# ScalarE copies two turned slices ahead of the fourth square and the root, at the end of each request

## The chip, the core and the metric

The kernel runs on one core of a Trainium2 chip. The metric is the device time of one execution in microseconds (us); lower is better. The core has five engines that matter here, each with its own instruction queue: TensorE (PE, with its weight loads as PEld), VectorE (DVE), ScalarE (ACT), GpSimd (POOL) and SyncE (SP, which here only issues transfers). Engines wait for one another on semaphores. An instruction whose semaphore has not come holds up everything behind it in its engine's queue.

## The reference

One encoder layer runs on two requests, a prompt of 1024 tokens and a sample of 512, with 1024 channels. What matters for the change is the end of the first half of the layer: the new residual, its RMS norm, and the router of the experts.

```python
x = x + mix @ w_out[l]                                   # the residual, SEQ x 1024
xn = rmsnorm(x, norm2_g[l])                              # x * rsqrt(mean(x*x) + eps) * g
aff = softmax(xn @ w_router)                             # 16 experts, over experts
gate, idx = top_k(aff.T, C)                              # C = 2*SEQ/16 tokens for each expert
xe = xn[idx]                                             # the experts' inputs are gathered from xn
```

## The kernel before

The program runs five stages one after the other: mixer(0), gating(0) for the prompt, mixer(1), gating(1) for the sample, and then the 16 experts on the tokens of both. Each stage is a block of its own: no engine starts the next one until all have ended the last one.

A gating stage works in chunks of 512 tokens: the prompt has two (numbered R = 0 and 1), the sample one (R = 2). In a chunk, steps t = 0 to 31 load and split a piece of weights each and multiply with it. Steps 24 to 27 and 28 to 31 are the two halves of the output projection (512 channels each). At step 27 and at step 31 `residual` on VectorE adds the four products (128 tokens each, i = 0 to 3) to `xres`, the residual.

Behind a chunk's last step comes its `route`, whose parts are numbered with t = 0 to 12. For a chunk that is not its request's last one, these are woven into the matrix work of the next chunk. For the last chunk of a request ("late" in the diff) nothing is left to weave them into, and they run alone, in this order:

- ScalarE, t = 0 and 1: `square` of the four tiles of `xres`, with the row sum into `stat`. Each square waits for the residual of its tile.
- VectorE, t = 2, `inverse`: a small `tensor_scalar` that waits for all four squares, then, behind ScalarE's `root` (Sqrt), a `reciprocal`.
- TensorE, `turn(R, k)`, k = 0 to 7: each k turns (transposes) one slice of 128 channels of `xres`, in four transposes of 128 x 128, into PSUM bank 6 for even k and bank 7 for odd k. `turned` copies it into `xn2T`: ScalarE the even k (L1373), VectorE the odd ones (L1465). Turn k waits for the copy of turn k-2, since it writes the same bank. The early half, k = 0 to 3, lies in the first half of the channels; in a last chunk it is turned and copied at steps 29 and 30. The late half, k = 4 to 7, waits for the last residual and runs at t = 5 (4 and 5) and t = 6 (6 and 7).
- t = 7, ScalarE: `scaled(R, 0)`, the first tile of the normed rows, which waits for the reciprocal. POOL multiplies each scaled tile by the norm's weights and issues two stores, `resid` and `normed`.
- t = 8: `logits` on TensorE, 64 small products (L1277) from all eight slices of `xn2T`, then ScalarE's copy; t = 10: turned logits, softmax on VectorE with the factor from `stat`, ScalarE's Exp (`exps`), and behind it on ScalarE `scaled` for tiles 1 to 3; t = 12: the affinities are turned and VectorE keeps them. In the sample's stage VectorE then picks the top tokens of the sample's experts (eight rounds of three instructions) and writes gates and indices.

The order on each engine is the order in which the program was written; nothing reorders it.

Of the kernel before, what the change touches and what calls it, by code (L numbers as in the profile page):

```python
# [179 lines left out]
def encoder(nc, x, rel_bias, norm1_g, w_in, w_attn_br, w_four_br, w_gate, b_gate, w_out, norm2_g,  # L180
            w_router, w_eg, w_eu, w_ed, final_g, identity, one_hot, pos_prompt, pos_sample, chan, y):
    ctx = ExitStack()
    with ctx:
# [926 lines left out]
        def gating(s):  # L1110
            base, n = SEQS[s]
            nch = n // CH
            chunk0 = sum(SEQS[r][1] // CH for r in range(s))
# [7 lines left out]
            def part_free(q):  # L1121

                done = sum(1 for r in range(q + 1) if by_act(r) == by_act(q))
                return (m_sig if by_act(q) else m_gat), done
# [19 lines left out]
            def out_part(nb, i):  # L1144
                return 4 * STEPS + 4 * nb + i
# [14 lines left out]
            with nc.Block() as block:  # L1160
# [167 lines left out]
                def _(act):  # L1328
# [25 lines left out]
                    def scaled(R, i):  # L1354
                        if i == 0:
                            act.wait_ge(r_rstd, R + 1)
                            if R:
                                act.wait_ge(r_st, 32 * 4 * R)
                        act.activation(xn2[s][:, i, :], xres[s][:, i, :], ACT.Copy, scale=stat[:, 44 + i:45 + i]).then_inc(r_xs, 1)

                    def square(R, i):
                        act.wait_ge(*part_free(R * PARTS + out_part(1, i)))
                        if R or i:
                            act.wait_ge(r_ssq, 4 * R + i)
                        act.activation(junk2[s][:, :], xres[s][:, i, :], ACT.Square, accum_out=stat[:, 32 + i:33 + i]).then_inc(r_ssq, 1)

                    def root(R):
                        act.wait_ge(r_var, R + 1)
                        act.activation(stat[:, 40:44], stat[:, 36:40], ACT.Sqrt).then_inc(r_std, 1)

                    def turned(R, k):
                        act.wait_ge(r_T, KT * R + k + 1)
                        act.activation(xn2T[s][:, k, :], ps[:, 6, :], ACT.Copy).then_inc(r_TevA, 1)  # L1373

                    def logits(R):
                        act.wait_ge(r_lg, R + 1)
                        act.activation(lgT[s][:, :], ps[:, 6, 0:P], ACT.Copy).then_inc(r_lgev, 1)

                    def exps(R):
                        act.wait_ge(r_sm, 6 * R + 3)  # L1380
                        act.activation(ex[s][:, :, :], ex[s][:, :, :], ACT.Exp).then_inc(r_exp, 1)

                    def route(R, t):
                        if t < 2:
                            square(R, 2 * t)
                            square(R, 2 * t + 1)
                        if t == 2:
                            root(R)
                        if 3 <= t <= 6 and not (R == chunk0 + nch - 1 and t < 5):
                            turned(R, 2 * (t - 3))  # L1390
                        if t == 7:
                            scaled(R, 0)
                        if t == 8:
                            logits(R)
                        if t == 10:
                            exps(R)
                            for i in range(1, 4):
                                scaled(R, i)
# [5 lines left out]
                    for c in range(nch):  # L1404
                        for t in range(PIECES):
                            high(c * PIECES + t + 2)
                            if t < 3 * STEPS and t % 3 < 2:
                                sigmoid(c, t)
                            if 3 <= t <= 3 * STEPS and t % 3 == 0:
                                mix_high(c, t // 3 - 1)  # L1410
                            if c + 1 < nch and 3 * STEPS + 2 <= t < 3 * STEPS + 6:
                                cut_branches(c + 1, t - 3 * STEPS - 2)
                            if c:
                                route(chunk0 + c - 1, t)
                            if c == nch - 1 and t in (3 * STEPS + 5, 3 * STEPS + 6):
                                turned(chunk0 + c, 2 * (t - 3 * STEPS - 5))
                    for t in range(13):
                        route(chunk0 + nch - 1, t)
# [500 lines left out]
```

## Time and profile before

| what | value |
|---|---|
| time, median of 3 runs | 3124.96 us (3124.76 to 3126.41) |
| the profiled execution | 3122.43 us, its span 3120.6 us |
| TensorE busy, share of the span | 2973.2 us, 95% |
| VectorE busy | 1887.8 us, 60% |
| ScalarE busy | 1458.2 us, 47% |
| POOL busy | 167.5 us, 5% |
| TensorE's granted clock, mean over the span | 0.978 |

The busy shares are averages over the whole program. The stretches that the change touches are two, each some ten us long: the end of the prompt's gating stage (838 to 866 us) and the end of the sample's (1277 to 1306 us). There TensorE is mostly idle, so each has to be read by itself, in order of time. The granted clock is given as a share of full speed: 1.00 is 2.4 GHz and 0.50 is 1.2 GHz.

### The profile page before, as it was taken

What the parts mean: (1) busy time and instruction counts of PE and PEld (TensorE: products, weight loads), DVE (VectorE), ACT (ScalarE), POOL (GpSimd) and SP (SyncE); (2) the same over time, 40 slices, a digit from 0 to 9 for tenths busy, and PEclk for the clock granted to TensorE, in tenths of its full rate; (3) what the DMA queues carried; (4) which work ended last, traced back from release to release, by engine and by line L of the source; (5) the groups of instructions that cost most, each with busy time, mean ns of one, the idle gap of its engine ahead of it and who ended that gap; (6) DMA issues with size and microseconds to landing.
All of it is one profiled execution on the core that took longest, in us unless ns stands there. A gap on an engine that the chain in (4) does not pass through costs nothing.

```text
span 3120.6 us, 44917 instructions
## 1 busy us (share of the span) xinstructions
PE 2973.2 (95%) x17588; PEld 2648.5 (85%) x17588; DVE 1887.8 (60%) x2703; ACT 1458.2 (47%) x1928; POOL 167.5 (5%) x177
## 2 busy tenths in 40 slices
PE   6999998999869999599999999999999999999997
PEld 6887957888658778499999999999999999999996
DVE  4322234444257643477777777778777777777776
ACT  3322313233323232355555556556555555655655
POOL 0000000001100000200000001100000000100000
PEclk9999999999989999799999999999999999999998
DMA  4221104335252033577777777777777777786876
GB/s 143 85 67 55 58 1 128 104 92 175 79 170 94 25 108 128 202 233 239 228 250 248 240 232 253 237 241 243 246 225 253 243 240 237 239 254 222 259 238 232
DMA packets 487556, 565.35 MB, mean 181 GB/s; under 512 B 23851, under 2 KB 398259, under 8 KB 487340
## 3 DMA queue, kind: packets, MB, share of 16 engines
q1 hardware_dynamic: 474748, 518.24, 50.9%
q0 software_dynamic: 12720, 45.88, 5.4%
q8 instruction: 63, 1.03, 0.1%
q14 instruction: 25, 0.20, 0.0%
HBM read 524.59 MB, written 39.47 MB: 181 GB/s over the span
## 4 chain that ended last, share of the span: by engine, by line
PE 57%; DVE 0%; DMA 0%; ACT 0%; issue 0%; POOL 0%; POOLq 0%; ACTq 0%; DVEq 0%
PE ps L1677 26%; PE ps L1679 12%; PE ps L1696 4%; PE ps L1700 4%; PE ps L1697 4%; PE ps L1698 4%; PE ps L1701 4%; PE ps L1660 0%; PE ps L1662 0%; DMA xgS<-normed,idx_inS 0%; DVE raw L1850 0%; ACT fsquare L1773 0%; POOL out_y_dram L1647 0%; DVE xsplit L1796 0%; DVE xgP L1874 0%
## 5 line engine op out<-in xcount | busy, mean ns | idle before, releaser
L1677 PE MATMUL ps<-xsplit,wh 128*128 128x384 f32 x4096 | 1168.3, 359 | 2.7 <-DVE xsplit L1796 2.7
L1679 PE MATMUL ps<-xsplit,wl 128*128 128x192 f32 x4096 | 1026.4, 251 | 0.0
L1789 DVE TENSOR_TENSOR wl<-raw,wh 128x2048 fp32r<-128x2048 f32 x384 | 876.5, 2283 | 92.0 <-ACT wh L1722 90.8
L1722 ACT ACTIVATE wh<-raw 128x2048 fp32r<-128x2048 f32 x384 | 733.9, 1912 | 312.3 <-PE ps L1701 297.9
L1679 PEld LDWEIGHTS ps<-xsplit,wl 128*128 128x128 f32 x4096 | 783.6, 191 | 0.6
L1677 PEld LDWEIGHTS ps<-xsplit,wh 128*128 128x128 f32 x4096 | 770.1, 188 | 3.5 <-issue 2.9
L1736 ACT ACTIVATE low<-ps 128x384 f32<-128x384 f32 x256 | 126.0, 492 | 435.0 <-PE ps L1679 435.0
L1805 DVE TENSOR_TENSOR gu<-ps,low 128x384 f32<-128x384 f32 x256 | 142.7, 557 | 220.8 <-ACT low L1736 220.8
L1427 DVE TENSOR_TENSOR plow<-praw,phigh 128x1024 fp32r<-128x1024 f32 x96 | 118.8, 1238 | 162.1 <-ACT phigh L1334 161.8
L1696 PE MATMUL ps<-wh,hsplit 128*128 128x512 f32 x512 | 201.3, 393 | 0.0
L1700 PE MATMUL ps<-wh,hsplit 128*128 128x512 f32 x512 | 199.6, 390 | 0.0
L1697 PE MATMUL ps<-wh,hsplit 128*128 128x512 f32 x512 | 199.5, 390 | 0.0
L1698 PE MATMUL ps<-wl,hsplit 128*128 128x512 f32 x512 | 199.4, 389 | 0.0
L1701 PE MATMUL ps<-wl,hsplit 128*128 128x512 f32 x512 | 199.4, 389 | 0.0
L632 PE MATMUL ps<-whigh,xh 128*128 128x256 f32 x576 | 169.1, 294 | 2.2 <-DVE xlo L897 2.2
L1211 PE MATMUL ps<-xh,phigh 128*128 128x512 f32 x384 | 152.2, 396 | 18.9 <-DVE plow L1427 18.9
L633 PE MATMUL ps<-wlow,xh 128*128 128x256 f32 x576 | 164.0, 285 | 0.0
L1334 ACT ACTIVATE phigh<-praw 128x1024 fp32r<-128x1024 f32 x96 | 101.2, 1055 | 134.0 <-DMA praw<-in_w_out_dram 59.8
L634 PE MATMUL ps<-whigh,xlo 128*128 128x256 f32 x576 | 163.8, 284 | 0.0
L1212 PE MATMUL ps<-xlo,phigh 128*128 128x512 f32 x384 | 151.1, 394 | 0.0
L1213 PE MATMUL ps<-xh,plow 128*128 128x512 f32 x384 | 151.0, 393 | 0.0
L1348 ACT ACTIVATE sig<-ps,bg 128x512 f32<-128x512 f32 x48 | 33.1, 690 | 190.8 <-PE ps L1213 190.8
(251 smaller groups left out, 4296.6 us busy)
## 6 DMA issues: line engine op xcount, KB each, us to landing
raw<-in_w_exp_gate_dram SPq DMA_DIRECT2D x128, 1024.0 KB, 5.4
raw<-in_w_exp_up_dram SPq DMA_DIRECT2D x128, 1024.0 KB, 7.8
raw<-in_w_exp_down_dram SPq DMA_DIRECT2D x128, 1024.0 KB, 7.0
wraw<-in_w_in_dram SPq DMA_DIRECT2D x24, 1024.0 KB, 5.3
praw<-in_w_gate_dram SPq DMA_DIRECT2D x96, 256.0 KB, 3.0
praw<-in_w_out_dram SPq DMA_DIRECT2D x48, 256.0 KB, 2.9
praw<-in_w_four_br_dram SPq DMA_DIRECT2D x24, 384.0 KB, 3.5
xres<-in_x_dram POOLq DMA_DIRECT2D x3, 2048.0 KB, 9.5
```

Of the source, the lines that this page charges most:

```text
L632: pe.matmul(bank, tokens(X, k), whigh[w][:, k, :], start=k == 0, stop=False)
L633: pe.matmul(bank, tokens(X, k), wlow[w][:, k, :], start=False, stop=False)
L634: mm = pe.matmul(bank, tokens(XL, k), whigh[w][:, k, :], start=False, stop=k == KT - 1)
L1677: pe.matmul(ps[:, bank, 0:2 * CAP], wh[:, q % AHEAD, tile], xsplit[:, k, :, :].rearrange("p s t -> p (s t)"), start=k == 0, stop=False)
L1679: mm = pe.matmul(ps[:, bank, CAP:2 * CAP], wl[:, q % AHEAD, tile], xsplit[:, k, 0, :], start=False, stop=k == KT - 1)
L1696: pe.matmul(prompt, hsplit[:, k, H_LOW], wh[:, q % AHEAD, cols], start=first, stop=False)
L1697: pe.matmul(prompt, hsplit[:, k, H_HIGH], wh[:, q % AHEAD, cols], start=False, stop=False)
L1698: pe.matmul(prompt, hsplit[:, k, H_HIGH], wl[:, q % AHEAD, cols], start=False, stop=end)
L1700: pe.matmul(sample, hsplit[:, k, H_SAMPLE], wh[:, q % AHEAD, cols], start=first, stop=False)
L1701: mm = pe.matmul(sample, hsplit[:, k, H_SAMPLE], wl[:, q % AHEAD, cols], start=False, stop=end)
L1722: act.activation(cut_part(wh, q), raw_part(q), ACT.Copy).then_inc(w_high, 1)
L1789: dve.tensor_tensor(cut_part(wl, q), raw_part(q), cut_part(wh, q).bitcast(F32), ALU.subtract).then_inc(w_cut, 1)
```

## The change

On ScalarE, and only for the last chunk of each request, the two copies `turned(R, 4)` and `turned(R, 6)` move from t = 5 and 6, behind `square` 3 and `root`, to t = 1, between `square` 2 and `square` 3. TensorE's order, VectorE's order with its copies of k = 5 and 7, POOL and SyncE stay as they are. No instruction is added or taken away.

```diff
                     def route(R, t):
+                        late = R == chunk0 + nch - 1
                         if t < 2:
                             square(R, 2 * t)
+                            if late and t == 1:
+                                turned(R, 4)
+                                turned(R, 6)
                             square(R, 2 * t + 1)
                         if t == 2:
                             root(R)
-                        if 3 <= t <= 6 and not (R == chunk0 + nch - 1 and t < 5):
+                        if 3 <= t <= 6 and not late:
                             turned(R, 2 * (t - 3))
```

## Rows read from the trace of the kernel before

**Rows 1.** Page: busy us (share of the span) and instructions of each engine.

```profile
PE 2973.2 (95%) x17588; PEld 2648.5 (85%) x17588; DVE 1887.8 (60%) x2703; ACT 1458.2 (47%) x1928; POOL 167.5 (5%) x177
```

**Rows 2.** Timeline, end of the sample's gating: start, duration, engine, line, operation, count, [idle before <-releaser].

```profile
1277.41 1.06 ACT L1365 ACTIVATE junk<-xres 128x1024 f32<-128x1024 f32 x1 [0.21 <-DVE xres L1455]
...
1277.43 1.09 PE L1266 MATMUL ps<-ident,xres 128*128 128x128 f32 x8 [0.78 <-DVE xres L1455]
...
1278.58 1.28 ACT L1369 ACT_TABLE_LOAD   x1
...
1279.99 0.58 ACT L1373 ACTIVATE xn2T<-ps 128x512 f32<-128x512 f32 x1
1280.11 0.18 DVE L1461 RECIPROCAL stat<-stat 128x4 f32<-128x4 f32 x1 [1.35 <-ACT stat L1369]
1280.21 0.66 DVE L1465 COPY xn2T<-ps 128x512 f32<-128x512 f32 x1
...
1280.71 1.94 PE L1266 MATMUL ps<-ident,xres 128*128 128x128 f32 x8 [2.18 <-ACT xn2T L1373]
1281.83 0.60 ACT L1373 ACTIVATE xn2T<-ps 128x512 f32<-128x512 f32 x1 [1.27 <-PE ps L1266]
1282.33 1.14 ACT L1359 ACTIVATE xn<-xres,stat 128x1024 f32<-128x1024 f32 x1
1282.69 0.69 DVE L1465 COPY xn2T<-ps 128x512 f32<-128x512 f32 x1 [1.82 <-PE ps L1266]
...
1283.53 3.64 PE L1277 MATMUL ps<-xn2T,wrg 128*32 128x128 f32 x64 [0.88 <-DVE xn2T L1465]
```

**Rows 3.** Timeline, end of the prompt's gating.

```profile
838.05 1.06 ACT L1365 ACTIVATE junk<-xres 128x1024 f32<-128x1024 f32 x1 [0.21 <-DVE xres L1455]
...
842.02 0.60 ACT L1373 ACTIVATE xn2T<-ps 128x512 f32<-128x512 f32 x1 [0.81 <-PE ps L1266]
...
840.85 0.66 DVE L1465 COPY xn2T<-ps 128x512 f32<-128x512 f32 x1
842.46 0.69 DVE L1465 COPY xn2T<-ps 128x512 f32<-128x512 f32 x1 [0.95 <-PE ps L1266]
...
841.35 1.06 PE L1266 MATMUL ps<-ident,xres 128*128 128x128 f32 x8 [2.19 <-ACT xn2T L1373]
843.29 3.57 PE L1277 MATMUL ps<-xn2T,wrg 128*32 128x128 f32 x64 [0.88 <-DVE xn2T L1465]
```

**Rows 4.** Windows: from:to, length, busy (count) of each engine, granted clock PEclk, DMA share, GB/s.

```profile
842.00:846.00 4.00, 3.12 (x58) 2.92 (x60) 0.69 (x1) 1.63 (x2) 2.20 (x1) 0.68 0.02 4
846.00:850.00 4.00, 1.66 (x22) 0.82 (x13) 1.29 (x6) 3.07 (x5) 1.41 (x4) 0.90 0.59 233
...
1280.00:1284.00 4.00, 2.41 (x20) 2.07 (x24) 1.45 (x3) 2.20 (x4) 0.38 (x1) 0.54 0.00 0
1284.00:1288.00 4.00, 3.50 (x61) 2.85 (x53) 0.08 (x1) 0.76 (x2) 3.11 (x3) 0.61 0.17 66
```

**Rows 5.** Timeline, PE: the logits of the prompt's first chunk, within matrix work.

```profile
707.56 1.96 PE L1277 MATMUL ps<-xn2T,wrg 128*32 128x128 f32 x64
```

**Rows 6.** Timeline: what ends the sample's gating, and the next stage's first transfer.

```profile
1283.62 2.36 POOL L1202 TENSOR_TENSOR xn<-xn,g 128x1024 f32<-128x1024 f32 x1 [50.71 <-ACT xn L1359]
...
1288.98 3.21 ACT L1359 ACTIVATE xn<-xres,stat 128x1024 f32<-128x1024 f32 x3
...
1305.36 0.15 DVE L1533 CAST idxS<-ps 64x16 uint32<-64x16 f32 x1
...
1301.00 0.55 POOL L1205 DMA_DIRECT2D normed<-xn  x1
...
1306.46 0.37 SPq L1108 DMA_DIRECT2D raw<-in_w_exp_gate_dram  x1
```

**Rows 7.** Timeline: the last store of the prompt's gating, and the next stage's first transfer.

```profile
860.66 0.55 POOL L1205 DMA_DIRECT2D normed<-xn  x1
...
866.46 0.33 SPq L529 DMA_DIRECT2D xinA<-in_x_dram  x1
```

## The prediction

> **What bounds the kernel now.** I read the page first. TensorE is busy for 95% of the span [rows 1], so over the whole program a change on ScalarE counts only where TensorE is idle. It is idle where the change lies. The stages are fenced from each other, so whatever makes the end of a gating stage later makes everything behind it later, one for one, and the prompt's and the sample's stage each pay once. So the question is which chain ends these two stages, and for that I read the timeline of both, engine by engine.
>
> In the sample's stage [rows 2] the last residual lets two things go at once: ScalarE's fourth square at 1277.41 and TensorE's turns 4 and 5 at 1277.43. Behind the square come the table load for the root (1278.58), the root, and VectorE's reciprocal at 1280.11. Only now do both copies of the first late pair run: ScalarE's copy 4 at 1279.99 and VectorE's copy 5 at 1280.21, as each stood behind the square's chain in its own queue. Turn 6 starts at 1280.71, 0.14 us behind the end of copy 4, turn 7 follows it, copies 6 and 7 start at 1281.83 and 1282.69, and the logits at 1283.53. The reader should see two things: copy 4 was ready to go well before it ran, which the change uses; and copy 5 was ready as well, but stays behind the reciprocal, which the change leaves so. The prompt's stage has the same pattern [rows 3].
>
> What ends the stages hangs on the logits [rows 6]: ScalarE's last three scaled tiles start at 1288.98, behind the Exp; from them POOL goes on to its last store at 1301.00. VectorE goes from the same logits over the affinities and the top tokens to 1305.36. The next stage's first transfer leaves at 1306.46. In the prompt's stage the last store is at 860.66 and the next stage starts at 866.46 [rows 7]. Both tails begin behind the softmax of the logits, so whichever is last, a shift of the logits is a shift of the end.
>
> **The change, step by step.** Nothing is added or removed: two copies of 0.60 us trade places with a square of 1.06 us, a table load of 1.28 us and the root. No transfer is moved, and nothing passes a queue of SP or POOL. What changes is whom the waits hold. ScalarE now waits at copy 4 for turn 4, and at copy 6 for turn 6, with the fourth square behind both. Behind the square, on VectorE, stand `inverse` and copies 5 and 7, and TensorE's turn 7 and logits wait for those.
>
> First, how late is the fourth square? Turn 4 starts at 1277.43 as before. At full clock the copy starts 0.67 us behind its turn (841.35 to 842.02 [rows 3]), so copy 4 starts at 1278.10 and ends at 1278.70. Turn 6 follows 0.14 us later, 1278.84 (turns 4 and 5 are through at 1278.52 [rows 2]), and copy 6 again 0.67 us behind, 1279.51. The next instruction on ScalarE starts 0.50 us behind the start of such a copy (1281.83 to 1282.33 [rows 2]): square 3 at 1280.01 in place of 1277.41, 2.6 us late. In the prompt's stage the same terms hold and the square moves from 838.05 by the same 2.6 us. Of these, the two copies' own work is 1.1 us; 1.5 us is ScalarE standing idle for TensorE's turns.
>
> Second, what passes on? Square 3, table load, root, reciprocal and copy 5 are one chain without slack, and all move by 2.6 us. Copy 5 starts at 1282.81 and ends at 1283.47; turn 7, now the last one, starts 0.14 us later, 1283.61. Before, turn 7 had to queue behind turn 6; now turn 6 is done long before, and this is the gain that the change does bring. Copy 7 needs four transposes: 1.12 us at the low clock (1280.71 to 1281.83 [rows 2]), 0.67 us at the full one. At the low clock it starts at 1284.73, against 1282.69: 2.04 us late. In the prompt's stage copy 5 starts at 843.45, ends at 844.11, turn 7 starts at 844.25 and copy 7 at 845.37 at the low clock or 844.92 at the full one, against 842.46: 2.91 or 2.46 us late.
>
> Third, which clock? In the sample's stage the second pair of turns already ran slow after 2.18 us of idleness, 1.94 us for eight; in the prompt's stage after 2.19 us it still ran at full clock, 1.06 us for eight [rows 2, 3]. Now TensorE idles for some 4.2 us ahead of turn 7 (from about 1279.4 to 1283.6). In the windows around the logits the mean clock is 0.68 and 0.54 [rows 4], so it fell to the lower level (1.2 GHz) in both stages soon after. I take turn 7 as slow in both.
>
> The Trainium skill (TensorE: Matmul & The Clock Gate, section HAM oscillation — how this bites in real kernels) says that a gap in TensorE's work lets the clock be throttled, so that the next burst starts at the low one; by it the wider gap makes turn 7 slow in both stages, +4.95 us. By the prompt's row as it stands, full speed after its gap, the prompt's stage would cost 0.45 us less, +4.5 us.
>
> Fourth, the logits. They took 3.57 and 3.64 us [rows 2, 3], all of it nearly at the low clock, against 1.96 us for the same 64 products in the full-speed chunk [rows 5]. A low clock again costs nothing new. But they now run later, 846.2 to 849.8 and 1285.6 to 1289.2, and the clock was back by about 846.8 and 1287.1 (0.90 over 846 to 850 and 0.61 over 1284 to 1288 are 0.8 us and 3.1 us at half [rows 4]). Should it return at the same moments, 85% and 59% of the products would run at full speed: 0.85 x 1.61 = 1.4 us and 0.59 x 1.68 = 1.0 us saved. It came back only when the logits had run for 3.5 us, though, so that it comes back at the same distance from their start is nearer to the rows. I take 0.35 us off for both together, an estimate; the bounds are 0 and 3.3 us (all of both at full clock).
>
> Fifth, what is covered. The first scaled tile waits for the reciprocal, now 1282.9 in place of behind copy 6 at 1282.33 [rows 2]: 0.6 us late, and 1.1 us in the prompt's stage. POOL's first product (1283.62, 2.36 us) and its stores still end ahead of the second tile, which comes after 1288.98 [rows 6]; cost nothing. Without that cover it would be these 0.6 and 1.1 us, already under the shift of the logits.
>
> The sum: 2.04 + 2.91 - 0.35 = +4.6 us. Against the profiled execution's own 3122.43 us (a span of 3120.6 and 1.8 around it) that makes 3127.0; the median of the runs lies 2.5 us above that execution, so 3124.96 + 4.6 = 3129.6 us, 0.15% slower. About 0.2% (6.2 us) is what a measurement can tell from no change, so by that bound this is no change.
>
> **The rivals.**
>
> *A: the delay passes in full, as above.* +4.0 to +5.5 us, 3129.0 to 3130.5. Both stage ends hang on the logits, and copy 5 cannot leave before the reciprocal. Chance 0.60.
>
> *B: the clock gives part of it back.* The logits, running later and close behind turn 7, meet the clock's return. At the moments of before that is 4.95 - 2.4 = +2.5 us; with turn 7 and the logits all at full clock in both stages, 2.46 + 1.59 - 3.3 = +0.75 us. 3125.7 to 3129.0. Against it: both logits of before ran slow nearly to their end. Chance 0.19.
>
> *C: slower by over 0.2%.* Needs 1.3 us beyond the full 4.95. If the moved copies made ScalarE load a table once more, 1.28 us each [rows 2], it would be 4.95 + 2.56 = +7.5 us, 3132.5. Against it: copies 4 and 6 ran behind the root without a load. The transposes of the affinities falling into the low clock add by the ratio of the turns (1.94 to 1.06) under 1 us together, not enough alone. Chance 0.16.
>
> *D: the other side, faster.* The late pair's copies were the only thing that held the logits, and the square finds its room beside them. Then copy 5 stays at 1280.21 and turn 7 starts at 1281.01, copy 7 at 1282.13, 0.56 us earlier; in the prompt's stage 842.32, 0.14 us earlier: -0.7 us, 3124.3. It decides only if the square loses under those 0.56 and 0.14 us, and it would have to be let go with turn 4, where both wait for the same residual. For over 0.2% faster no row has a price. Chance 0.03.
>
> *E: the stage ends do not hang on the logits* but on the first tile, 0.6 + 1.1 = +1.7 us or less, or on nothing moved. 3125 to 3126.7. The order of POOL's tiles speaks against it. Chance 0.02.
>
> **How the numbers follow.** A is the likeliest, 3129.6 us. The runs of before spread over 1.65 us, which is added to the ends: from B's lower half, 3125.7, to A's 5.5 us and that spread, 3132.0. Outside lie C's extra loads and D. Chances: faster by over 0.2% 0.03 (what D leaves for something not seen); slower 0.17 (C, and a little of A carried over the bound by the spread); the same 0.80.
>
> **What would show it.** In the profile after: copies 4 and 6 (L1373) about 0.7 and 2.1 us behind the start of turn 4; the fourth square 2.6 us behind it; copy 5 still right behind the reciprocal; a gap of 4 us ahead of four transposes alone; the logits 2.0 us (sample) and 2.9 us (prompt) further from the last residual than before; and the first transfers of the following stages, at 866.46 and 1306.46 before, later by 2.9 and by the sum. I am wrong if the square starts under 1 us late, if the logits take near 2 us, if a table load stands ahead of a copy, or if the next stage starts by another amount than its logits moved.

## The result, and the profile after

| | before | after |
|---|---|---|
| time, median | 3125.71 us (3124.76 to 3130.69, 20 runs) | 3133.03 us (3128.53 to 3135.85, 20 runs) |
| ratio of the runs, 95% interval | | 1.0019 [1.0012, 1.0025] |
| the profiled execution's span | 3120.6 us | 3132.3 us |

The change makes the kernel slightly slower. The ratio is +5.9 us (3.8 to 7.8), the medians differ by 7.3 us, and the forecast was +4.6 us. The forecast 3129.6 us is within the interval of the ratio; the measured median, 3133.0 us, is 1.0 us above the upper end of my range. The page shows the same work on every engine:

```profile
PE 2980.5 (95%) x17588; PEld 2652.8 (85%) x17588; DVE 1888.5 (60%) x2703; ACT 1458.5 (47%) x1928; POOL 168.1 (5%) x177
```

The two stretches have to be read again. First the timeline at the end of the sample's gating stage, against [rows 2]. The last residual ends at 1288.08 here, 1277.38 before.

```profile
1288.14 1.09 PE L1266 MATMUL ps<-ident,xres 128*128 128x128 f32 x8 [0.78 <-DVE xres L1459]
1288.83 0.60 ACT L1373 ACTIVATE xn2T<-ps 128x512 f32<-128x512 f32 x1 [0.92 <-PE ps L1266]
1289.57 0.63 PE L1266 MATMUL ps<-ident,xres 128*128 128x128 f32 x4 [0.34 <-ACT xn2T L1373]
1290.24 0.60 ACT L1373 ACTIVATE xn2T<-ps 128x512 f32<-128x512 f32 x1 [0.81 <-PE ps L1266]
1290.73 1.05 ACT L1365 ACTIVATE junk<-xres 128x1024 f32<-128x1024 f32 x1
...
1293.42 0.18 DVE L1465 RECIPROCAL stat<-stat 128x4 f32<-128x4 f32 x1 [1.35 <-ACT stat L1369]
1293.52 0.66 DVE L1469 COPY xn2T<-ps 128x512 f32<-128x512 f32 x1
1294.32 0.63 PE L1266 MATMUL ps<-ident,xres 128*128 128x128 f32 x4 [4.12 <-DVE xn2T L1469]
1294.99 0.69 DVE L1469 COPY xn2T<-ps 128x512 f32<-128x512 f32 x1 [0.81 <-PE ps L1266]
1295.82 3.18 PE L1277 MATMUL ps<-xn2T,wrg 128*32 128x128 f32 x64 [0.88 <-DVE xn2T L1469]
...
1318.29 0.37 SPq L1108 DMA_DIRECT2D raw<-in_w_exp_gate_dram  x1
```

ScalarE stands idle for 0.92 and 0.81 us for its two turns, and the fourth square starts 2.6 us behind the residual in place of 0.03 us. Copy 5 still follows the reciprocal by 0.10 us. TensorE waits 4.12 us for it ahead of turn 7; its longest wait before was 2.18 us, for copy 4, ahead of turn 6 [rows 2]. Here turn 7 still ran at full clock (0.63 us for four, 1.94 for eight before), and the logits took 3.18 us. The prompt's stage shows the same, against [rows 3], with turn 7 and the logits slow:

```profile
844.44 0.60 ACT L1373 ACTIVATE xn2T<-ps 128x512 f32<-128x512 f32 x1 [0.81 <-PE ps L1266]
844.93 1.05 ACT L1365 ACTIVATE junk<-xres 128x1024 f32<-128x1024 f32 x1
...
847.72 0.66 DVE L1469 COPY xn2T<-ps 128x512 f32<-128x512 f32 x1
849.65 0.69 DVE L1469 COPY xn2T<-ps 128x512 f32<-128x512 f32 x1 [1.27 <-PE ps L1266]
...
848.52 1.09 PE L1266 MATMUL ps<-ident,xres 128*128 128x128 f32 x4 [4.12 <-DVE xn2T L1469]
850.48 3.64 PE L1277 MATMUL ps<-xn2T,wrg 128*32 128x128 f32 x64 [0.88 <-DVE xn2T L1469]
...
873.73 0.33 SPq L529 DMA_DIRECT2D xinA<-in_x_dram  x1
```

The granted clock of this stretch (windows, columns as in [rows 4]) tells why. It is 0.98 while ScalarE does its square and TensorE idles, and 0.50 by the time turn 7 and the logits run:

```profile
844.00:848.00 4.00, 0.40 (x4) 0.16 (x2) 0.55 (x3) 3.29 (x6) 0.00 (x0) 0.98 0.00 0
848.00:852.00 4.00, 2.60 (x36) 2.26 (x40) 1.07 (x2) 0.98 (x1) 2.57 (x2) 0.50 0.02 4
```

In the rest of the text a stage's length is counted from the end of the last residual addition to the first transfer of the next stage. It is 28.4 us (prompt) and 29.1 us (sample) before, 31.4 and 30.2 us after: +3.0 and +1.1 us. The copy of the logits moved by just as much (+3.0 and +1.15 us), so the stage ends do hang on it. The link is POOL. Its second product waits for the scaled tile behind the Exp; this is the wait in the sample's stage, first before and then after:

```profile
1290.19 2.35 POOL L1202 TENSOR_TENSOR xn<-xn,g 128x1024 f32<-128x1024 f32 x1 [2.78 <-ACT xn L1359]
```

```profile
1302.04 2.34 POOL L1202 TENSOR_TENSOR xn<-xn,g 128x1024 f32<-128x1024 f32 x1 [3.32 <-ACT xn L1359]
```

From there POOL works without a pause to its last store, and the next stage's first transfer leaves 5.8 us (prompt) and 5.4 to 5.5 us (sample) behind the start of that store. So it does in every profile of every kernel here, but for the prompt's stage with the added delay. VectorE's choice of the top tokens does not end the sample's stage.

That is +4.1 us, but the two profiled spans differ by 11.7 us. Setting the same products of the two traces against each other puts the other 7.6 us into stretches that the change does not touch: +0.4 us at TensorE's first instruction, +1.8 us up to 65 us, +2.1 us between 400 and 520 us, +1.7 us between 880 and 925 us and +2.0 us between 1050 and 1130 us, less 0.3 us at the start of the experts. All but the first of these are places where TensorE ran at the lower level for a time. Up to 65 us the column PEclk does not show it, it is 1.00 in both profiles; the products do. From 28 to 32 us the kernel before runs 32 of them, the change 18. First before, then after:

```profile
28.00:32.00 4.00, 4.00 (x32) 3.62 (x31) 3.68 (x5) 1.51 (x3) 0.00 (x0) 1.00 0.00 0
```

```profile
28.00:32.00 4.00, 3.94 (x18) 3.97 (x19) 3.44 (x3) 1.40 (x3) 0.00 (x0) 1.00 0.00 0
```

The last six runs below are there to settle this part.

### The profile page after: what moved, and what is told of

Read it like the earlier page. It is cut to its first block, busy times and chain, and to the rows that moved or that the text cites. A ratio compares the mean times of both kernels' runs of the same rounds, so it can differ in the third digit from the quotient of the medians.

```text
span 3132.3 us, 44917 instructions
## 1 busy us (share of the span) xinstructions
PE 2980.5 (95%) x17588; PEld 2652.8 (85%) x17588; DVE 1888.5 (60%) x2703; ACT 1458.5 (47%) x1928; POOL 168.1 (5%) x177
## 4 chain that ended last, share of the span: by engine, by line
PE 57%; DVE 0%; DMA 0%; ACT 0%; issue 0%; POOL 0%; POOLq 0%; ACTq 0%; DVEq 0%
PE ps L1681 26%; PE ps L1683 12%; PE ps L1700 4%; PE ps L1704 4%; PE ps L1701 4%; PE ps L1702 4%; PE ps L1705 4%; PE ps L1664 0%; PE ps L1666 0%; DMA xgS<-normed,idx_inS 0%; DVE raw L1854 0%; ACT fsquare L1777 0%; POOL out_y_dram L1651 0%; DVE xsplit L1800 0%; DVE xgP L1878 0%
```

## The experiments

All kernels ran beside the kernel before. The lengths of the two stages come from one profile each.

| run | prompt's stage | sample's stage | time, median | before, beside it | ratio |
|---|---|---|---|---|---|
| before, three profiles | 28.4, 28.5, 28.4 | 29.1, 29.0, 29.0 | | | |
| change, three profiles | 31.4, 31.5, 31.4 | 30.2, 31.2, 31.0 | 3133.21 (11 runs of the second) | 3127.22 | 1.0018 [1.0009, 1.0027] |
| prompt only | 31.5, 31.5 | 29.0, 28.9 | 3131.88 | 3125.79 | 1.0018 [1.0008, 1.0027] |
| sample only | 29.4 | 31.0 | 3128.88 | 3125.79 | 1.0009 [1.0000, 1.0018] |
| copy 4 only | 30.1 | 29.1 | 3127.91 | 3125.79 | 1.0004 [0.9995, 1.0013] |
| idle work | 32.0 | 31.6 | 3134.47 | 3125.79 | 1.0027 [1.0017, 1.0037] |
| added delay, prompt | 30.4 | 29.0 | 3129.18 | 3127.22 | 1.0007 [0.9998, 1.0016] |
| both engines' copies ahead | 27.3 | 26.9 | 3121.36 | 3127.22 | 0.9979 [0.9970, 0.9988] |
| square, copies, root | 26.6 | 26.2 | 3120.55 | 3127.22 | 0.9974 [0.9963, 0.9986] |

**One request at a time.** The same reorder, switched on for one request:

```diff
-                        late = R == chunk0 + nch - 1
+                        last = R == chunk0 + nch - 1
+                        late = s == 0 and last          # s == 1 in the other kernel
...
-                        if 3 <= t <= 6 and not late:
+                        if 3 <= t <= 6 and not late and not (last and t < 5):
```

> The reorder in the prompt's stage alone; the sample's stage as before. From the start of turn 4 to the next stage's first transfer the profile of before has 28.4 us (prompt) and 29.0 us (sample). Theory A (the square's delay passes in full): 31.3 us in the prompt's stage, +2.9 as in the profile of the changed kernel, and 29.0 us in the sample's; time +2.9 us at the median. Rival 1 (the whole of the measured +7 us belongs to the two stages, also through what they do to later stretches): more than +4 us here. Rival 2 (the cost comes from the sample's stage only): 0.

> The reorder in the sample's stage alone. Theory A: the prompt's stage 28.4 us, the sample's 30.1 to 31.1 us (+1.1 in the profile of the changed kernel, +2.0 when turn 7 and the logits run at the low clock); time +1.1 to +2.0 us. The sum of this and the prompt's alone should be the whole change, 4 to 5 us. Rival 1 (more is lost outside the two stages): more than +3 us.

The stages say what theory A says: 31.5 us for the prompt's with the sample's untouched at 29.0, and 31.0 us for the sample's. Each request pays for itself. The unchanged prompt's stage of the second kernel was 29.4 us long, not 28.4: there turns 6 and 7 ran slow with no change at all (copies 6 and 7 at 4.46 and 5.31 us behind the residual, against 4.00 and 4.44). At the same clock the prompt's logits start 8.20 us behind the residual with the reorder and 6.15 us without: 2.05 us, in both stages alike. The third microsecond of the prompt's stage is the clock. The times of these kernels, +6.1 and +3.1 us at the median, are both above their stages; the intervals (2.5 to 8.4 us and 0 to 5.6 us) hold the stages' +3.0 and +2.0 us.

**Half of the move.** Copy 6 goes back behind the root:

```diff
                             if late and t == 1:
                                 turned(R, 4)
-                                turned(R, 6)
...
-                        if 3 <= t <= 6 and not late:
+                        if 3 <= t <= 6 and not (late and t < 6):
```

> Only copy 4 goes ahead of the fourth square, copy 6 stays behind the root, in both stages. Theory A: the square is late by only one turn and one copy, 1.2 us in place of 2.6, copy 5 by as much; turn 7 no longer queues behind turn 6. Logits +0.2 to +0.7 us in the sample's stage, +1.1 to +1.5 us in the prompt's; time +1.3 to +2.2 us. Rival (any copy ahead of the square costs the same, since what costs is the wait for turn 4): as the change, +4 us or more.

The rival falls. The square starts 1.24 us behind the residual, the prompt's logits 6.80 us behind it (5.27 before) and the sample's 6.33 us (6.15 before). The stages cost 1.6 and 0 us. Much of this difference is again the clock: turn 7 was slow in the prompt's stage, where it had been fast before, and fast in the sample's, where it had been slow. At the low clock in both, the logits start 6.80 us against 6.15 us, 0.65 us late. So one turn and one copy ahead of the square, which make copy 5 1.2 us late, get about half of that back, since turn 7 no longer queues behind turn 6. The second pair makes copy 5 another 1.4 us late and gets nothing more back.

**The square late, the copies where they were.** ScalarE does copies of its own ahead of the square:

```diff
+                            if t == 1 and R == chunk0 + nch - 1:
+                                idle_work(R)     # waits for the last residual, three copies, waits for them
                             square(R, 2 * t + 1)
```

> The order of before, but in both last chunks ScalarE does three copies of its own (128x1024, 128x1024, 128x512, into rows that are overwritten later) ahead of the fourth square, which makes it some 2.6 us late; the late half's copies stay behind the root. It adds this work and leaves nothing out. Theory A (what costs is the square's delay, and the moved copies give a little back through an early turn 6): the logits 2.6 us late in both stages and turns 6 and 7 both at the low clock, so +3.1 us (prompt) and +2.6 us (sample), time +5.2 to +6.1 us, about 1 us more than the change. Rival (the delay of the square is hidden and the place of the copies costs): near 0.

The prompt's stage in the timeline:

```profile
843.78 2.52 ACT L1373 ACTIVATE xn<-xres 128x1024 f32<-128x1024 f32 x3 [0.21 <-DVE xres L1466]
846.33 1.06 ACT L1366 ACTIVATE junk<-xres 128x1024 f32<-128x1024 f32 x1
...
848.90 0.58 ACT L1382 ACTIVATE xn2T<-ps 128x512 f32<-128x512 f32 x1
...
849.63 1.94 PE L1267 MATMUL ps<-ident,xres 128*128 128x128 f32 x8 [4.74 <-ACT xn2T L1382]
```

The square is 2.55 us late, and the logits start 8.7 us behind the residual in both stages, +3.4 and +2.55 us. By the stages, the delay of the square alone makes more than the whole cost of the change (6.2 us against 4.1 to 5.1); the intervals of the runs overlap. Against it, the change starts its logits 0.5 us sooner at the same clock (8.2 us): this is what the moved copies give back.

**VectorE's copies freed as well.**

```diff
+                        late = R == chunk0 + nch - 1
                         if t == 2:
+                            if late:
+                                turned(R, 5)
+                                turned(R, 7)
                             inverse(R)
-                        if 3 <= t <= 6 and not (R == chunk0 + nch - 1 and t < 5):
+                        if 3 <= t <= 6 and not late:
                             turned(R, 2 * (t - 3) + 1)
```

> The change, and on VectorE also copies 5 and 7 ahead of inverse in both last chunks. Theory (copy 5 behind the reciprocal is what turns the square's delay into a delay of the logits): the square is 2.6 us late as in the change, yet turn 7 leaves about 2 us behind the last residual and the logits about 3.6 us behind it, against 5.3 and 6.2 us before and 8.2 and 7.7 us in the change. The scaled tile 0 still waits for the late reciprocal and stands ahead of the copy of the logits, so that this copy comes no earlier than 6.7 us behind the residual (8.9 and 9.8 before): 2.2 to 3.2 us gained in each stage, time -4 to -6 us against before. Rival (the square's chain itself bounds the end of the stage): no gain, +2 us or more.

Its timeline at the end of the sample's gating stage:

```profile
1278.14 0.60 ACT L1373 ACTIVATE xn2T<-ps 128x512 f32<-128x512 f32 x1 [0.81 <-PE ps L1266]
1278.63 1.05 ACT L1365 ACTIVATE junk<-xres 128x1024 f32<-128x1024 f32 x1
...
1281.53 1.15 ACT L1359 ACTIVATE xn<-xres,stat 128x1024 f32<-128x1024 f32 x1 [0.24 <-DVE stat L1465]
1282.59 0.26 ACT L1377 ACTIVATE lgT<-ps 128x128 f32<-128x128 f32 x1
...
1277.17 0.69 DVE L1469 COPY xn2T<-ps 128x512 f32<-128x512 f32 x1 [1.19 <-PE ps L1266]
1278.67 0.69 DVE L1469 COPY xn2T<-ps 128x512 f32<-128x512 f32 x1 [0.81 <-PE ps L1266]
...
1279.51 1.95 PE L1277 MATMUL ps<-xn2T,wrg 128*32 128x128 f32 x64 [0.88 <-DVE xn2T L1469]
```

The square is as late as in the change (2.65 us behind the residual), yet the logits start 3.52 us behind the residual, not 7.7, and at full clock: 1.95 us for the 64. The table load, the root and the reciprocal now run beside the logits. So it was copy 5 behind the reciprocal that turned the square's delay into a delay of the stage. The logits end at 1281.46, but their copy waits until 1282.59, behind the scaled tile and so behind the late square. It still comes 2.3 and 3.2 us sooner than before, as I expected, but the stages are only 1.2 and 2.2 us shorter, about 1 us less than I expected. They no longer hang on that copy:

```profile
1282.83 2.34 POOL L1202 TENSOR_TENSOR xn<-xn,g 128x1024 f32<-128x1024 f32 x1 [51.32 <-ACT xn L1359]
...
1283.78 1.48 DVE L1480 TENSOR_TENSOR ex<-ex,smx 128x64 f32<-128x64 f32 x1
...
1286.67 2.35 POOL L1202 TENSOR_TENSOR xn<-xn,g 128x1024 f32<-128x1024 f32 x1
```

POOL stands idle for under 0.1 us before its second product, where it had waited 2.3 and 2.8 us before. The end now hangs on POOL's first product, and so on the reciprocal and the late square. VectorE's small product of the softmax, which took 0.22 us before, takes 1.48 us here and ends 0.1 us behind POOL's product.

**The square first, then the copies, then the root.** As the last kernel, with `turned(R, 4)` and `turned(R, 6)` behind `square(R, 3)`:

> Both engines: the fourth square first, then copies 4 and 6 (ScalarE), copies 5 and 7 ahead of inverse (VectorE), then the root. Theory: the square is not late (0 us), copy 4 starts 1.2 us behind the residual, the logits at about 4 us; the reciprocal at about 4.7 us, the copy of the logits at 6.5 us or when they end. Time -4 to -7 us against before, and at least as good as with the square behind the copies. Rival (the place of the square among ready copies is of no account once VectorE's copies are free): the same as that kernel within 0.5 us in each stage.

```profile
1282.05 1.06 ACT L1365 ACTIVATE junk<-xres 128x1024 f32<-128x1024 f32 x1 [0.21 <-DVE xres L1459]
...
1283.11 0.58 ACT L1373 ACTIVATE xn2T<-ps 128x512 f32<-128x512 f32 x1
...
1286.85 1.15 ACT L1359 ACTIVATE xn<-xres,stat 128x1024 f32<-128x1024 f32 x1 [0.24 <-DVE stat L1465]
1287.91 0.26 ACT L1377 ACTIVATE lgT<-ps 128x128 f32<-128x128 f32 x1
```

The square fills the time in which ScalarE would have waited for turn 4. The logits start 3.75 us behind the residual (0.2 us later), but their copy 5.89 us behind it (0.7 us sooner), and both stages are 0.7 us shorter again, 1.9 and 2.9 us shorter than before. The reciprocal and POOL's first product come 0.7 us sooner as well, and POOL goes on to its second one without a wait here too. At the median it is 6.7 us faster than before, with the other at 5.9 us; the runs do not separate these two.

**The rest of the difference.** One product of 128x1024 on POOL, which nothing uses, at the very end of the prompt's stage, in the order of before:

```diff
                     pool.wait_ge(r_st, 32 * 4 * (chunk0 + nch))
+                    if s == 0:
+                        pool.tensor_tensor(junk2[s][:, 0:1024], g2[s][:, 0:1024], g2[s][:, 0:1024], ALU.mult).then_inc(r_late, 1)
+                        pool.wait_ge(r_late, 1)
```

> The order of before; at the very end of the prompt's gating stage POOL does one more product of 128x1024 (2.35 us and two semaphores) whose result nothing uses. It adds this work alone. It asks where the rest of the measured difference comes from, as the reorder in the prompt's stage alone cost +5.3 us in the mean of its runs, while its stage was only 3.0 us longer in the profile. Theory A (a delay passes one for one): 2.5 to 3 us more from the residual to the next stage, time +2.5 to +3 us. Rival (a delay at this place also moves the next stage's bursts against the moments at which TensorE's clock changes): +4 to +6 us in the mean, with the difference in stretches with a lower granted clock behind 866 us. Rival (the reorder itself costs something outside its stage): +2.5 to +3 us here, +5 there.

The stage grew by 2.0 us, less than I expected, and the median by 2.0 us. So by the stage and the median a delay here passes about one for one. The interval of the runs (-0.6 to +5.0 us) is too wide to exclude the rival of an amplified delay, and this profile too has the stretch 880 to 925 us 1.9 us longer. Then the change, before and the reorder of the prompt were profiled again:

> The changed kernel again, beside the others on this chip. Theory A: the two stages +2.0 us each where turn 7 and the logits run at the same clock as before, +4 to +5 us together; the measured difference 5 to 7 us, of which what goes beyond the stages lies in stretches with other granted clocks. Rival (the first measurement drew bad runs): +4 us.

> The kernel before, profiled again, to see what its stretches do with no change at all. Theory A (what the change's profile has outside the two stages is the clock, drawn anew in each execution): the stretches 23 to 65 and 400 to 520 us are about 2 us longer than in the first profile of before, as in all the others, and the prompt's stage lies between 28.4 and 29.4 us. Rival (the changed kernel really is longer in these stretches): as the first profile of before, within 0.3 us.

> The kernel before a third time. Theory A as for the second. Whether the stretch from 880 to 925 us (the first matrix work behind the prompt's stage), which was 1.6 to 3.0 us longer in both profiles of the change, in the reorder of the prompt alone and behind the added delay, is ever so long with nothing changed: once in the three at least by theory A, never by the rival that a later start of this stretch costs more on average.

> The changed kernel a third time. Theory A: the square 2.6 us late in both stages, stages 31.4 and 30.2 to 31.2 us long. The stretch from 880 to 925 us is between 0 and 2 us longer than in the first profile of before; the rival has it again 1.6 us or more.

> The reorder in the prompt's stage alone, profiled again: the stage 31.4 us, the sample's 29.0 us; the stretch from 880 to 925 us 0 to 3 us longer than in the first profile of before by theory A, always 1.6 us or more by the rival.

The windows of 900 to 920 us, PEclk being the third number from the end. First the kernel before, its first profile:

```profile
900.00:920.00 20.00, 17.66 (x78) 14.61 (x79) 10.86 (x10) 4.18 (x4) 0.00 (x0) 1.00 0.51 163
```

The same kernel, its second profile:

```profile
900.00:920.00 20.00, 17.28 (x71) 14.13 (x70) 7.24 (x6) 2.75 (x4) 0.00 (x0) 0.83 0.27 82
```

The change, its first profile:

```profile
900.00:920.00 20.00, 17.29 (x99) 15.26 (x98) 9.31 (x9) 5.22 (x4) 0.00 (x0) 0.91 0.26 79
```

The change, its third profile:

```profile
900.00:920.00 20.00, 17.29 (x89) 14.67 (x88) 7.94 (x8) 5.24 (x5) 0.00 (x0) 1.00 0.32 99
```

Both kernels have executions with and without the lower clock here. The kernel before, with nothing changed, was 2.8 and 3.0 us longer from 880 to 925 us in its second and third profile than in its first (and gave 2.5 us back by 1130 us); the change was 1.7, 1.6 and -0.1 us longer (and by 1130 us 2.0 us more, 0.8 and 0.1 us less), the prompt alone 3.0 and 1.7 us. The rival "never without a change" falls. In 400 to 520 us the two further profiles of before are 2.0 and 2.3 us longer than its first: that first profile, which I took my rows from, was a short one there. In 23 to 65 us my expectation held only once (0 and 1.9 us). All profiles of before give spans of 3120.6, 3123.0 and 3126.0 us, those of the change 3132.3, 3132.8 and 3126.7 us, those of the prompt alone 3129.1 and 3131.5 us, with stages that agree within 0.15 us (before) and within 1 us (the change). Most of what spreads is outside.

## Why the prediction was right, and where it was short

**What ends the stages, and one for one:** right for the change. The copy of the logits and the next stage moved by the same amount in the change, in its halves and with the idle work. In the two kernels with VectorE's copies freed they did not: the copy came 2.3 to 4.0 us sooner and the next stage 1.2 to 2.9 us. There the ends hang on the first scaled tile, which is what my rival E says, and the cover that I counted on for POOL's first product is used up.

**How late the square comes:** right, 2.6 us forecast and 2.61 us measured, with the two idle waits in it (0.92 and 0.81 us).

**What passes on:** right. Copy 5 stayed behind the reciprocal and moved by 2.6 us; turn 7 without turn 6 ahead of it gave 0.5 us back. Forecast +2.04 us in the sample's stage and +2.91 us in the prompt's at the low clock, measured at the low clock +2.1 us (second profile) and +3.0 us. The idle work and the freed copies on VectorE showed both halves of it: the square's delay alone makes the logits late, and only with copy 5 behind the reciprocal.

**Which clock:** turn 7 was slow in all three profiles in the prompt's stage. In the sample's the logits took 3.18, 3.64 and 3.64 us; turn 7 was at full clock in one profile, slow in one and between in one. What I took off for the clock's return in the logits, 0.35 us for both stages, was 0 in the second profile; together with turn 7's clock it was 0.9 us in the first and 0.2 us in the third. The 0.45 us for a slow turn in the prompt's stage, which stood against a row of the same stage at full clock, was right. The Trainium skill (TensorE: Matmul & The Clock Gate, section HAM oscillation — how this bites in real kernels) has a gap in the work throttle the clock; the trace agrees in the prompt's stage, three times of three behind 4.12 us of idleness, and in the sample's only in part, as one turn 7 behind the same 4.12 us ran at full clock (0.63 us for four transposes).

**What is covered:** right. POOL's first product started 1.1 us later in the prompt's stage (849.13), and its stores were issued by 852.9, 4.3 us ahead of the second product.

**The sum:** +4.6 us forecast; the stages measured +4.1, +5.1 and +4.8 us. The runs gave +5.9 us (3.8 to 7.8). The step that was short is the range: I set the spread of all else at 1.65 us, from three runs of before. Twenty runs of it spread over 5.9 us and twenty of the change over 7.3 us, since the lower clock falls differently in several stretches of each execution. With A's 5.5 us and a spread of that size the upper end would have taken in 3133.0. The base was low as well, by 0.75 us: three runs of before had the median 3124.96, twenty have 3125.71. That the forecast +4.6 us lies in the middle of what the three pairs of stages gave is in part luck, as the 0.35 us for the clock was an estimate between bounds of 0 and 3.3 us, and the profiles gave 0 to 0.9 us.

Rival A was it. B's full return of the clock was not seen. C's extra table load did not come: the row of loads is the same, one ahead of each root and each Exp. D and E are out for this change by the positions above.

**What stays open:** the runs of the change give some 1 us more than the stages, and most of the other kernels show more of it, with either sign. By the ratio the prompt alone gives +5.6 us (stage +3.0), the idle work +8.4 us (+6.2), the sample alone +2.8 us (+2.0), both engines' copies ahead -6.6 us (-3.3), and the square first -8.1 us (-4.8); only copy 4 alone (+1.3 against +1.6) and the added delay (+2.2 against +2.0) do not. Each is within its interval but one: the -3.3 us of both engines' copies lie just outside -3.8 to -9.4 us. So what the change does outside the two stages may be more than chance. Whether the clock falls a little more often where the next stage starts later, or the draws were uneven, so few profiles of each cannot tell. From 880 to 1130 us together, the five profiles with the reorder in the prompt's stage are 3.7, 0.8, -0.2, 0.6 and 3.7 us longer than the first of before, and its two others 0.4 and 0.5 us.

## What to carry to other kernels

When a copy is moved ahead of a chain on one engine, look at its twin on the other engine: here two engines shared four copies, and freeing only ScalarE's half left the last copy behind the same reciprocal, now later. Put an instruction that is ready between a producer and the one that waits for it (the square filled ScalarE's wait for the turn), and not behind the wait. A chain that several steps share costs by its latest member, so price the delay that the move itself makes before counting what it frees. And when a wait is removed, ask what the next engine does then: once the logits came early, POOL's first product bounded the stage, and 1.1 us of what the copy of the logits had gained was lost in each.

## What the runs showed of the hardware that I had not expected

TensorE's granted clock changes at other places in each execution of one and the same kernel, and this makes most of the spread of the span: 3120.6, 3123.0 and 3126.0 us before, with the two changed stretches equal within 0.15 us. TensorE's first instruction, 0.3 and 0.8 us later in the second and third, makes the rest. Compared with a change of 5 us, one profile's span says little; the stretch itself does. The same 64 products of the logits took 1.95 us where TensorE had nowhere idled for more than 0.9 us since the last residual, and 3.2 to 3.64 us where it had idled for 2.2 us or more. With the copies freed on both engines the logits start 1.7 and 2.6 us sooner than before and end 3.4 and 4.3 us sooner, since they run at full clock; of this the stages kept 1.2 and 2.2 us.

VectorE's product of 128x64 in the softmax takes 0.22 us in every stage in which POOL is idle. In the four stages in which it starts during POOL's product of 128x1024, it takes 1.47 to 1.48 us and ends 0.1 us behind that product, while the two instructions just before it, also during POOL's product, take their usual 0.22 us. No run here isolates what holds it.
